# Top-2 routing of a decoder's expert layer: logits by halves, root steps beside the choice, three rank products for five

## The diff under test

Of the last layer, tile 1 is turned, copied and multiplied with the router's matrix in two halves, the first half beside the last `xo` product. The product of the rows with the gain is made without the root, in VectorE's order ahead of the choice; the root's factor is put into `first_hot`, and ScalarE applies it to the rows that are scattered (`x_rows`). Both tiles' mean squares come from ScalarE. The root's steps share their drains with the steps of tile 1's choice. The rank products take both tiles at once, and one idle product in place of two precedes them.

```diff
@@ -319,7 +319,7 @@
             pool.wait_ge(sem("xn_rows"), 2)
             pool.wait_ge(sem("row_no"), 1)
             for k in range(2 * TT):
-                pool.indirect_dma_start(expert_rows, bass.IndirectOffsetOnAxis(row_no[:, k:k + 1], 0), xn[:, k % TT, :],
+                pool.indirect_dma_start(expert_rows, bass.IndirectOffsetOnAxis(row_no[:, k:k + 1], 0), x_rows[:, k % TT, :],
                                         None).then_inc(sem("rows_out"), 16)
             pool.wait_ge(sem("rows_out"), 16 * 2 * TT)
             pool.wait_ge(sem("routed"), 1)
@@ -874,8 +874,8 @@
 
         def pe_moe(pe):
             pe_idle_products(pe, 2)
+            pe.wait_ge(sem("x_gained"), 3)
             pe.wait_ge(sem("first_hot"), 1)
-            pe.wait_ge(sem("xn_rows"), 2)
             for k in range(KC):
                 for i in range(TT):
                     ins = pe.matmul(psG[:, k, :], xn[:, i, k * P:(k + 1) * P], first_hot[:, i, :],
@@ -997,6 +997,9 @@
                     act.activation(g2[:, 0:2], g2[:, 0:2], ACT.Exp).then_inc(sem("gate_exp"), 1)
                     act.activation(warm, ident[:, 0:1], ACT.Silu)
                     act_first_rows_hi(act)
+                    for i in range(TT):
+                        act.activation(x_rows[:, i, :], xn[:, i, :], ACT.Copy, scale=norm_rs[:, 6 + i:7 + i]) \
+                            .then_inc(sem("xn_rows"), 1)
                 elif what == "y":
                     if isinstance(ip, int):
                         act.wait_ge(sem("last_T"), 1)
@@ -1145,6 +1148,7 @@
         last_hot = sc[:, 5376:5632].rearrange("p (t s) -> p t s", t=TT)
         last_to_token = sc[:, 5632:5888]
         yg = sc[:, 0:4096].rearrange("p (k d) -> p k d", k=2 * TT)
+        x_rows = sc[:, 2048:4096].rearrange("p (t d) -> p t d", t=TT)
         psG = psf[:, 1024:2048].rearrange("p (k s) -> p k s", k=KC)
         rt = headsT[:, 8, 0:192]
         logits = rt[:, 0:16].rearrange("p (t e) -> p t e", t=TT)
@@ -1159,6 +1163,7 @@
         chosen = rt[:, 148:164].rearrange("p (t e) -> p t e", t=TT)
         g2 = rt[:, 164:172]
 
+        totals = rt[:, 172:180]
         n_f = rt[:, 180:184]
         slot = rt[:, 124:126]
         from_last = rt[:, 126:130].rearrange("p (j t) -> p j t", j=2)
@@ -1372,13 +1377,26 @@
         def xo_acc(b, i):
             return ps[:, (LIN if i else 0) + b, :]
 
-        def pe_logits(pe, i):
+        def pe_logits(pe, i, ks=range(KC)):
             pe.wait_ge(sem("w_router_g"), 1)
-            pe.wait_ge(sem("xT_sb"), i + 1)
-            for k in range(KC):
+            pe.wait_ge(sem("xT_sb"), 1 if i == 0 else 2 if ks[0] == 0 else 3)
+            for k in ks:
                 ins = pe.matmul(ps[:, 4 + i, 0:8], hTf[:, k, i * P:(i + 1) * P], w_router[:, k, :],
                                 start=k == 0, stop=k == KC - 1)
-            ins.then_inc(sem("logits"), 1)
+            if ks[-1] == KC - 1:
+                ins.then_inc(sem("logits"), 1)
+
+        def pe_turn_last(pe, b):
+
+            by, count = evacs[blk0["xo", L - 1] + b][1]
+            pe.wait_ge(sem(by), count)
+            for k in range(b * KC // 2, (b + 1) * KC // 2):
+                ins = pe.transpose(psTT[1][:, k, :], x_sb[:, 1, k * P:(k + 1) * P], ident)
+            ins.then_inc(sem("ffn_T"), 1)
+
+        def pe_router_inside(pe, _):
+            pe_turn_last(pe, 0)
+            pe_logits(pe, 0)
 
         def pe_xo(pe, l):
             s = blocks["xo", l]
@@ -1393,7 +1411,7 @@
                         pe_cross_probs_T(pe, l, 1)
                         between = out_second
                     elif b and l == L - 1:
-                        between = pe_logits
+                        between = pe_router_inside
                     pe_tile_slot(pe, s + b, i, xo_acc(b, i), 0, True, True, ("xo_L", 2 * l + i + 1) if b == 0 else None,
                                  between=between) \
                         .then_inc(sem("mm_done" if i else "tile0_done"), 1)
@@ -1460,15 +1478,14 @@
                     pe_turn_half(pe, "mix", x_sb, 0)
                 if l == 0:
                     pe_dense(pe, FFN0[0], N_DENSE, turn_next)
-            pe_turn_tile(pe, L - 1, 1)
-            pe_logits(pe, 1)
-            pe_idle_products(pe, 2)
+            pe_logits(pe, 1, range(0, KC // 2))
+            pe_turn_last(pe, 1)
+            pe_logits(pe, 1, range(KC // 2, KC))
+            pe_idle_products(pe, 1)
             pe.wait_ge(sem("chosen"), 1)
-            pe.matmul(ps[:, 6, 0:8], before_tri, chosen[:, 0, :], start=True, stop=True)
-            pe.matmul(ps[:, 6, 8:16], ones, chosen[:, 0, :], start=True, stop=False)
-            pe.matmul(ps[:, 6, 8:16], before_tri, chosen[:, 1, :], start=False, stop=True).then_inc(sem("ranks"), 1)
-            pe.matmul(ps[:, 5, 16:24], ones, chosen[:, 0, :], start=True, stop=False)
-            pe.matmul(ps[:, 5, 16:24], ones, chosen[:, 1, :], start=False, stop=True).then_inc(sem("totals"), 1)
+            pe.matmul(ps[:, 6, 0:16], before_tri, rt[:, 148:164], start=True, stop=False)
+            pe.matmul(ps[:, 6, 8:16], ones, chosen[:, 0, :], start=False, stop=True).then_inc(sem("ranks"), 1)
+            pe.matmul(ps[:, 5, 16:32], ones, rt[:, 148:164], start=True, stop=True).then_inc(sem("totals"), 1)
             pe_moe(pe)
 
 
@@ -1667,12 +1684,13 @@
                             .then_inc(sem("ffn_squares"), 1)
                     act.wait_ge(sem("ffn_rs"), l + 1)
                 else:
-                    for i in range(TT):
-                        act.wait_ge(sem("ffn_T"), 2 * l + i + 1)
-                        act.activation(hTf[:, :, i * P:(i + 1) * P], psTT[i], ACT.Copy).then_inc(sem("xT_sb"), 1)
-                        if i == 0:
-                            act.activation(sc[:, 4096:5120], x_sb[:, i, :], ACT.Square, accum_out=ss[:, i:i + 1]) \
-                                .then_inc(sem("ffn_squares"), 1)
+                    act.wait_ge(sem("ffn_T"), 2 * l + 1)
+                    act.activation(hTf[:, :, 0:P], psTT[0], ACT.Copy).then_inc(sem("xT_sb"), 1)
+                    act.activation(sc[:, 4096:5120], x_sb[:, 0, :], ACT.Square, accum_out=ss[:, 0:1]).then_inc(sem("ffn_squares"), 1)
+                    for b, ks in halves():
+                        act.wait_ge(sem("ffn_T"), 2 * l + b + 2)
+                        act.activation(hTf[:, ks, P:S], psTT[1][:, ks, :], ACT.Copy).then_inc(sem("xT_sb"), 1)
+                    act.activation(sc[:, 4096:5120], x_sb[:, 1, :], ACT.Square, accum_out=ss[:, 1:2]).then_inc(sem("ffn_squares"), 1)
                 if l == 0:
                     act_dense(act, FFN0[0], N_DENSE)
                     cnt.n = FFN0[0] + 3 * N_DENSE
@@ -1989,44 +2007,73 @@
                         v.wait_ge(sem("mm_done"), s + b + 1)
                     dst = x_sb[:, i, b * NB:(b + 1) * NB]
                     v.tensor_tensor(dst, xo_acc(b, i), dst, ALU.add).then_inc(sem("evac"), 1)
+                    if l == L - 1 and (i, b) == (0, 1):
+                        v.wait_ge(sem("gain_row"), 16)
+                        v.drain()
+                        dve_x_gained(v, 0, slice(0, D))
+                    if l == L - 1 and (i, b) == (1, 0):
+                        v.drain()
+                        dve_x_gained(v, 1, slice(0, NB))
                     if i == 1 and b == 0 and l < L - 1:
                         dve_split_to(v, cnt, min(s + 3, limit))
                         dve_ffn_lo(v, l, 0)
             dve_split_to(v, cnt, limit)
 
-        def dve_rows(v, i):
-            if i == 0:
-                v.wait_ge(sem("gain_row"), 16)
-            v.scalar_tensor_tensor(xn[:, i, :], x_sb[:, i, :], norm_rs[:, 6 + i:7 + i], gain_row, ALU.mult, ALU.mult) \
-                .then_inc(sem("xn_rows"), 1)
+        def dve_x_gained(v, i, c):
+            v.tensor_tensor(xn[:, i, c], x_sb[:, i, c], gain_row[:, c], ALU.mult).then_inc(sem("x_gained"), 1)
 
         def dve_router(v):
             v.drain()
-            v.wait_ge(sem("ffn_squares"), 2 * L - 1)
-            v.tensor_tensor_reduce(sc[:, 4096:5120], x_sb[:, 1, :], x_sb[:, 1, :], 1.0, 0.0, ALU.mult, ALU.add, ss[:, 1:2])
-            for i in range(TT):
-                v.wait_ge(sem("logits"), i + 1)
-                v.tensor_copy(logits[:, i, :], ps[:, 4 + i, 0:8])
-                v.drain()
-                v.max(top8[:, i, :], logits[:, i, :])
-                v.drain()
-                v.max_index(idx8[:, i, :], top8[:, i, :], logits[:, i, :])
-                v.drain()
-                v.tensor_copy(topi[:, i, :], idx8[:, i, :])
-                v.drain()
-                for j in range(2):
-                    v.tensor_scalar(oh[:, j, i, :], iota[:, 0:8], topi[:, i, j:j + 1], None, ALU.is_equal)
-                if i == 0:
-                    dve_rsqrt(v, "ffn", D, norm_rs[:, 6:8])
-                    v.drain()
-                    dve_rows(v, 0)
-            v.drain()
```

(58 more changed lines are left out.)

## The computation

```python
def rmsnorm(x, g):
    xf = x.astype(jnp.float32)
    y = xf * lax.rsqrt(jnp.mean(xf * xf, axis=-1, keepdims=True) + EPS)
    return (y * g.astype(jnp.float32)).astype(x.dtype)

def moe_swiglu(h, w_router, w_gu, w_down):
    ...
    logits = jnp.dot(t, w_router, preferred_element_type=jnp.float32)
    top_val, top_idx = lax.top_k(logits, TOP_K_EXPERTS)
    top_gate = jax.nn.softmax(top_val, axis=-1)
    gate = jnp.sum(jax.nn.one_hot(top_idx, N_EXPERTS, dtype=jnp.float32) * top_gate[..., None], axis=1)
    out = jnp.zeros(t.shape, jnp.float32)
    for e in range(N_EXPERTS):
        out = out + gate[:, e:e + 1] * swiglu(t, w_gu[e], w_down[e]).astype(jnp.float32)

# layer 1, behind the cross-attention:
    hf = rmsnorm(x, norm_ffn[l])
    x = x + moe_swiglu(hf, w_router[l // 2], w_gu_moe[l // 2], w_down_moe[l // 2])
```

## The kernel as it stood

| | |
|---|---|
| median of three runs | 1745.57 us (1745.45 to 1745.73) |
| profiled execution, its own time | 1748.16 us |
| its span in the trace | 1746.6 us |
| TensorE matmuls, busy | 1700.0 us, 97% |
| VectorE, busy | 1388.2 us, 79% |
| ScalarE, busy | 1103.3 us, 63% |
| share of the chain of waits on TensorE, VectorE, ScalarE | 85%, 7%, 3% |

### Profiler output for the unedited kernel

One profiled execution on the slowest core, in us unless ns is written; L12 is line 12 of the kernel. 1 busy time (PEld: TensorE's weight loads), 2 busy tenths in 40 slices (PEclk: granted clock), 3 DMA queues, 4 the chain that ended last, 5 costly groups with the idle time before them and its releaser, 6 DMA issues.

```text
span 1746.6 us, 22594 instructions
## 1 busy us (share of the span) xinstructions
PE 1700.0 (97%) x7816; PEld 1364.3 (78%) x7816; DVE 1388.2 (79%) x1367; ACT 1103.3 (63%) x1076; POOL 103.2 (6%) x73
## 2 busy tenths in 40 slices
PE   7999999999999999999999999999999999999998
PEld 5777777888778787768888888888888888888876
DVE  5789867544477987588898888888888888888996
ACT  4646456443355454557777777777777777777765
POOL 1000200000001002010000000000000000000450
PEclk9999999999999999989999999999999999999999
DMA  8533595545445337269999999999999999999994
GB/s 295 211 118 127 186 361 196 193 178 184 143 169 184 140 124 262 84 253 385 361 377 362 367 389 364 370 376 362 370 379 364 385 371 367 382 362 354 414 370 173
DMA packets 74114, 498.16 MB, mean 285 GB/s; under 512 B 8256, under 2 KB 9024, under 8 KB 17872
## 3 DMA queue, kind: packets, MB, share of 16 engines
q1 hardware_dynamic: 66560, 467.60, 70.8%
q0 software_dynamic: 7360, 29.87, 4.6%
q10 hardware_dynamic: 144, 0.03, 0.0%
HBM read 481.73 MB, written 15.73 MB: 285 GB/s over the span
## 4 chain that ended last, share of the span: by engine, by line
PE 85%; DVE 7%; ACT 3%; issue 2%; DVEq 1%; DMA 0%; ACTq 0%; SPq 0%
PE ps L588 27%; PE ps L582 26%; PE ps L578 26%; DVE w_lo L416 2%; PE ps L811 1%; DVE w_lo L1029 1%; ACT w_hi L411 1%; PE ps L508 1%; ACT scratch L1588 1%; DVE st L1699 0%; DVEq L1702 0%; PE ps L1278 0%; DMA raw<-in_layer_tiles 0%; PE ps L1362 0%; PE ps L855 0%
## 5 line engine op out<-in xcount | busy, mean ns | idle before, releaser
L1029 DVE TENSOR_TENSOR w_lo<-raw,w_hi 128x2048 fp32r<-128x2048 f32 x168 | 388.7, 2316 | 65.0 <-ACT w_hi L946 64.8
L578 PE MATMUL ps<-w_hi,hT_hi 128*128 128x512 f32 (+1 forms) x1520 | 427.8, 404 | 12.3 <-ACT hT_hi L550 5.3
L1029 DVE TENSOR_TENSOR w_lo<-z,w_hi 128x2048 fp32r<-128x2048 f32 x168 | 389.6, 2322 | 45.5 <-ACT w_hi L946 44.5
L588 PE MATMUL ps<-w_lo,hT_hi 128*128 128x512 f32 (+1 forms) x1520 | 413.7, 395 | 7.2 <-DVE w_lo L416 7.0
L582 PE MATMUL ps<-w_hi,hT_lo 128*128 128x512 f32 (+1 forms) x1520 | 413.3, 394 | 1.5 <-DVE hT_lo L557 0.9
L946 ACT ACTIVATE w_hi<-z 128x2048 fp32r<-128x2048 f32 x168 | 321.7, 1915 | 40.8 <-PE ps L588 35.8
L588 PEld LDWEIGHTS ps<-w_lo,hT_hi 128*128 128x128 f32 x1520 | 283.6, 189 | 76.6 <-DVE w_lo L416 9.8
L582 PEld LDWEIGHTS ps<-w_hi,hT_lo 128*128 128x128 f32 x1520 | 284.2, 189 | 71.1 <-DVE hT_lo L557 2.1
L946 ACT ACTIVATE w_hi<-raw 128x2048 fp32r<-128x2048 f32 x168 | 321.0, 1911 | 26.5 <-PE ps L588 26.5
L578 PEld LDWEIGHTS ps<-w_hi,hT_hi 128*128 128x128 f32 x1520 | 272.7, 190 | 70.1 <-ACT hT_hi L550 6.1
L416 DVE TENSOR_TENSOR w_lo<-raw,w_hi 128x2048 fp32r<-128x2048 f32 (+2 forms) x111 | 244.4, 2207 | 76.9 <-ACT w_hi L411 75.1
(11 more groups left out here) (293 smaller groups left out, 1001.5 us busy)
## 6 DMA issues: line engine op xcount, KB each, us to landing
z<-in_moe_tiles SPq DMA_DIRECT2D x168, 1024.0 KB, 6.9
raw<-in_moe_tiles SPq DMA_DIRECT2D x168, 1024.0 KB, 6.9
raw<-in_layer_tiles SPq DMA_DIRECT2D x68, 1024.0 KB, 4.9
raw<-in_dense_tiles SPq DMA_DIRECT2D x33, 1024.0 KB, 4.8
rows_of_experts<-z POOLq DMA_DIRECT2D x1, 8704.0 KB, 40.7
raw<-in_layer_tiles SPq DMA_DIRECT2D x8, 512.0 KB, 3.5
z<-rows_of_experts POOLq DMA_DIRECT2D x8, 512.0 KB, 10.2
rows_of_experts<-z POOLq DMA_DIRECT2D x7, 512.0 KB, 8.2
```

The costliest lines, as they stand in the source:

```text
L578: pe.matmul(acc, hi[:, k, cols], wh, start=start and j == 0, stop=False)
L588: ins = pe.matmul(acc, hi[:, k, cols], wl, start=False, stop=stop and j == len(hk) - 1)
L1029: v.tensor_tensor(w_lo[:, ring, :], moe_raw(p), w_hi[:, ring, :].bitcast(F32), ALU.subtract) \
```

## Forecast, written ahead of the run

The prediction took the chain of logits, choice and ranks, then TensorE, as the bound. An earlier choice (2.7 us) plus shorter rank products (0.85) made about 3.5 us, giving 1742.1 us, range 1739.7 to 1744.6.

## On the chip

About level: a run takes 0.43% more time than it did.

| | before | after |
|---|---|---|
| median of six runs each | 1745.65 us (1744.74 to 1747.32) | 1754.46 us (1752.62 to 1755.50) |
| ratio, 95% interval | | 1.0043 [1.0033, 1.0053] |
| span of the profiled execution | 1746.6 us | 1751.7 us |
| its own time | 1748.16 us | 1753.27 us |
| TensorE matmuls, busy | 1700.0 us | 1698.2 us |

The kernel became slower by 0.43%, some 7.5 us, where 3.5 us less had been forecast. 1754.46 lies above the range. The profiled execution of before (1748.16 us) took longer than any of the six, and that of after (1753.27) 1.2 us less than its median, so the two traces show a loss at the low end.

The account below looks back on a forecast made before the run.

Parts of the forecast that it names:

- the range: Forecast for the kernel's time: 1739.7 to 1744.6 us, likeliest 1742.1.
- The choice of tile 1: Last layer's routing: tile 1's choice was to end at about 748.6 us instead of 751.33, 2.7 us earlier.
- the rank products: Between choice and idle products: three of five products should take about 1.5 us instead of 2.35, 0.85 us more gained.
- the idle products: Four idle matmuls of 3.61 us before the gather: still gating it, as the one-hot matrix comes about 3 us earlier too.
- the uncertain term: TensorE's clock around idle products and gather: if denser logits keep it up, gain about 5.5 us; if late, about 1747.4.
- the likeliest case: Whole kernel at 1742.1 us, about 3.5 us gained, without the 1.8 us that a clock kept up would save.
- The row copies added on ScalarE: ScalarE after the routing: some 2.1 us of copies ahead of the next weight split, which has nearly that much room.
- what the gather gains early should reach the end: TensorE from 760 us on: busy 936.86 of 940 us, so the early gain should carry through to the kernel's end.
- the slower side: Clock back later, gather 2.6 us and first weight tile 2.8 us longer, about 1747.4 us; chance of slower 0.07.

## Review

### Why the prediction was wrong

The main cause of the slowdown is that the rows which the second expert needs came too late. The change lets ScalarE scale them in two copies behind the gathered rows' copies. So their scatter to DRAM began at 760.24 us in place of 755.68, although everything ahead of it ran earlier, and TensorE stood idle for 9.19 us until they had been loaded back. With nothing but these late copies added to the kernel before, it took 1757.28 us, 0.70% more than without, and TensorE waited 10.34 us at the same place. With the copies moved ahead in the changed kernel, right behind the gates, it took 1743.69 us, 0.13% less than the kernel before. With the late copies kept, but the second expert's rows read early from the kernel's input (not the right rows, but as many bytes), it took 1742.88 us, 0.24% less, and no wait for rows was left.

Times are compared below by a common mark, the turn of tile 0 on TensorE, at 736.82 us of the trace before and 735.83 after. Point by point:

- The choice of tile 1 was to come 2.7 us earlier, the rank products were to give 0.85 us more, and the idle products were to keep gating the gather. In the two traces this held: the choice came 3.0 us earlier by the common mark, from the choice to the idle products took 1.50 us for 2.35, and the experts' first product came 3.91 us earlier for 3.5.
- The clock was called the uncertain term. It ran as in the likeliest case: half under the idle products and into the gather, in both traces. But where it falls differs between executions, and no edit made that difference. The first expert product stood 24.48 us behind the mark in the trace before, and 22.97 in that of the kernel before with the late copies, whose routing is the same; there the clock had fallen by 740 to 745 us (0.71) and came back within 750 to 755. The changed routing stood at 20.42 to 20.84 us in four traces, and at 22.36 in the one whose clock fell that early (0.71 from 740 to 745 us; the copies moved right behind the gates). So the gain of the routing was 3.9 us between the two traces compared, but 0.6 us between the two in which the clock fell early. That it met the forecast of 3.5 is in part the luck of the pair that was traced.
- "The row copies added on ScalarE, some 2.1 us, stand ahead of the next weight split, which has nearly that much room." This is the step that failed. The copies took 2.18 us and the split did have the room: TensorE went from tile to tile without a wait up to 769 us. But the copies were counted against ScalarE's next work alone, and not followed to whoever reads what they write: scatter, landing, load, turn of the second expert's rows. Placed behind a wait for the gather, they delayed the scatters by more than their length. The scatter's start by the common mark moved from 18.9 to 24.4 us, 5.5 us.
- "... what the gather gains early should reach the end", since TensorE was busy for 936.86 of 940 us. The average hid a side chain through DRAM with 3.9 us of slack. The routing's gain alone used nearly all of it up, as it brings the demand forward. The sum by the common mark is: 5.5 us later start, 3.7 us earlier demand (44.8 us behind the mark in place of 48.5), 3.8 us longer chain (29.5 us from the first scatter to the landing in place of 25.7), less 3.9 us of slack, makes 9.1 us against 9.19 measured.
- The prediction's sentence on the slower side had the half clock coming back late, for 1747.4 us. The clock did cost, but as a consequence: it fell in the 9 us of idle time, and the work behind that took 2.3 us more. The Trainium skill, in "TensorE: Matmul & The Clock Gate", in its section "The HAM clock gate", has an idle TensorE return to 1.2 GHz, half of its 2.4. The trace agrees, with 0.50 granted from 785 to 794 us, of which TensorE stood idle up to 789.78.

The longer chain fits contention on the DMA engines, which is read from the traces and not shown by an edit. In the changed kernel the weight loads had begun at 754.3 us, 5.9 us ahead of the first scatter; before, they began at 758.3 us, 2.6 us behind it. From 765 to 780 us the DMA engines were full in both, at 398 to 429 GB/s after and 424 to 428 before, so the difference lies in the stretch ahead of that. The 3.8 us divide so: from the first scatter's start to the last one's took 7.7 us for 5.0, from the last one's start to its landing 11.7 for about 10.1, and the load 8.05 for 8.5. (The landing before is an estimate: 2.06 us ahead of the load's issue, as in the three other traces that show it.) Most of it is thus GpSimd's slower issue of the scatters. The chain was longer in each trace in which the weight loads began first: 27.2 us with the copies ahead of the gathered rows' copies (0.3 us ahead), 29.5 after (5.9), 30.8 in the kernel before with the late copies (3.8), for 25.7 before. It does not grow with that lead alone, and what sets its length stays open.

The Trainium skill says, in "DMA: Bandwidth & Descriptors", section "Issuing engines are not separate DMA queues", that DMAs of different issuing engines run on the same 16 DMA engines and interleave. The traces fit that, as GpSimd's scatters and SyncE's weight loads were under way together and the scatters took longer where the loads had begun first; no run took the weight loads away to test it. A load of 0.5 MB issued by GpSimd directly behind its four scatters took 13.5 us to land, and 3.6 us when issued ahead of them. The late start is shown by edits to be the cause of the wait; the earlier demand and the longer chain are read from the traces.

### What to carry to other kernels

When an operation moves to another engine, follow its result to every reader, and price the new start of that chain, not only the room on the engine that does it: here 2.18 us of copies, placed behind a wait, moved the scatters' start by 5.5 us, and TensorE then waited 9.2 us. A gain on the critical path brings forward the demand on every side chain, so look up the slack of each before counting it; the chain through DRAM had 3.9 us, and the demand came 3.7 us sooner. It is worth trying to put stores that something waits for ahead of a stream of loads: in the three traces in which the stream began first, the chain took 27.2 to 30.8 us, for 25.7. And one trace on each side can mislead by the clock alone: the first expert product stood up to 1.5 us apart in two traces with the routing of before, and up to 1.9 us in two with the changed one.

### What the runs showed of the hardware

The issue of one scatter on GpSimd took 0.96 to 2.11 us before and 1.06 to 2.98 us after; the four took from 755.68 to 761.7 and from 760.24 to 769.8. What makes one long is not shown: single issues took 0.96 us while weight loads were under way too, as the third and fourth before. And one wait of 9.19 us cost TensorE 11.5 us, as the work behind it ran at half clock at first and took 2.3 us more.
